# Neighbourhood attention: scaling of odd units on GpSimd, every fourth copy on ScalarE

### What does this kernel compute?

```python
def row(r):                      # one grid row of queries, 4 blocks of 16 columns
    ...
    s_loc = jnp.einsum('bjqhd,bjakhd->bhjqak', q_r, k_b).astype(jnp.float32) + bias.astype(jnp.float32)
    s_loc = jnp.where(valid[:, :, None, :], s_loc, neg).reshape(B, H, n_blk, NA_QCOLS, n_loc)
    s_ctx = jnp.einsum('bjqhd,bkhd->bhjqk', q_r, k_ctx).astype(jnp.float32)
    p = jax.nn.softmax(jnp.concatenate([s_loc, s_ctx], axis=-1), axis=-1).astype(v.dtype)
    ...
    o = (jnp.einsum('bhjqak,bjakhd->bjqhd', p_loc, v_b)
         + jnp.einsum('bhjqk,bkhd->bjqhd', p[..., n_loc:], v_ctx))
```

### What does the change do?

The scaling of odd units goes from ScalarE to GpSimd: `odd_rows(u)` multiplies `NA_ROWS[u % 6]` in place by column 3 of the unit's quarter of `stat`, spread over the 512 columns. GpSimd runs it for unit u-3 ahead of the bias of each even unit u from 4 on; the last two come behind the last bias. The semaphore `norm` becomes `norm_even` (ScalarE) and `norm_odd` (GpSimd). ScalarE keeps the scaling of even units, u-1 in odd steps, and behind it copies the turned rows of units 3, 7, 11 and so on, four steps late; VectorE leaves these copies out. `tc` becomes `turned` (VectorE) and `turned_fourth` (ScalarE), and TensorE waits for whichever copied the unit. VectorE's reciprocal of an odd unit waits for GpSimd's scaling of the unit four before, which reads the same column. ScalarE waits for the window values ahead of the stage.

```diff
--- before.py
+++ after.py
@@ -329,6 +329,12 @@
         def mla_turned(u):
             return (tmp_t if u % 4 < 2 else bias_t)[:, u % 2 * T:(u % 2 + 1) * T]
 
+        def turned_upto(u):
+            return u + 1 - (u + 1) // 4
+
+        def fourths_upto(u):
+            return (u + 1) // 4
+
         def head_of(u):
             return 2 * (u // 8) + u % 2, u // 2 % 4
         PM = view(big, 13312, 3, T)
@@ -483,7 +489,7 @@
         nfin = [dict(late, base=(4 + i) * KC, turn=5 + i, scaled_before=(5 + i) * KC) for i in range(2)]
         proj = st("proj", "done", "act", "dve")
         vn_landed = sem("window_values_landed")
-        ana = st("att_na", "s", "bias", "max", "exp", "inverse", "norm", "t", "tc", "pv", "oc")
+        ana = st("att_na", "s", "bias", "max", "exp", "inverse", "norm_even", "norm_odd", "t", "turned", "turned_fourth", "pv", "oc")
         amla = st("att_mla", "s", "max", "exp", "norm", "t", "tc", "pv", "oc")
         asw = st("att_sw", "s", "biased", "max", "norm", "t", "tc", "pv", "oc")
         lora = st("lora", "sq", "sq_used", "root", "normed")
@@ -1174,9 +1180,12 @@
                         lora_sums()
                 if 2 <= w < 16 + 2:
                     for u in (2 * w - 4, 2 * w - 3):
-                        pe.wait_ge(ana["norm"], u + 1)
+                        pe.wait_ge(ana["norm_odd" if u % 2 else "norm_even"], u // 2 + 1)
                         if u >= 2:
-                            pe.wait_ge(ana["tc"], u - 1)
+                            if (u - 2) % 4 == 3:
+                                pe.wait_ge(ana["turned_fourth"], fourths_upto(u - 2))
+                            else:
+                                pe.wait_ge(ana["turned"], turned_upto(u - 2))
                         for c in range(4):
                             last = nc.tensor.transpose(bank[:, 2 + u % 2, c * P:(c + 1) * P],
                                                        NA_ROWS[:, u % 6, c * P:(c + 1) * P], ident)
@@ -1184,7 +1193,9 @@
                 if w >= 3:
                     u = 2 * w - 6
                     h, j = head_of(u)
-                    pe.wait_ge(ana["tc"], u + 2)
+                    pe.wait_ge(ana["turned"], turned_upto(u + 1))
+                    if u >= 2:
+                        pe.wait_ge(ana["turned_fourth"], fourths_upto(u + 1))
                     if w == 3:
                         pe.wait_ge(lora["root"], 3)
                         pe.wait_ge(vn_landed, 16 * N_WINDOW_LOADS)
@@ -1926,7 +1937,8 @@
             def stat_col(u, i, n=1):
                 return stat[:, 16 * (u % 4) + i:16 * (u % 4) + i + n]
 
-            for i in range(NA_HEADS * N_BLK + 1):
+            act.wait_ge(vn_landed, 16 * N_WINDOW_LOADS)
+            for i in range(NA_HEADS * N_BLK + 4):
                 if i == 5:
                     act.wait_ge(lora["sq_used"], QR + 3)
                     act.wait_ge(lora["normed"], QR)
@@ -1935,11 +1947,17 @@
                     act.wait_ge(ana["max"], i + 1)
                     A(NA_ROWS[:, i % 6, :], NA_ROWS[:, i % 6, :], ACT.Exp, bias=stat_col(i, 0), scale=-1.0,
                       accum_out=stat_col(i, 2)).then_inc(ana["exp"], 1)
-                if i >= 1:
+                if i % 2 == 1 and i < NA_HEADS * N_BLK:
                     u = i - 1
                     act.wait_ge(ana["inverse"], u + 1)
                     A(NA_ROWS[:, u % 6, :], NA_ROWS[:, u % 6, :], ACT.Copy,
-                      scale=stat_col(u, 3)).then_inc(ana["norm"], 1)
+                      scale=stat_col(u, 3)).then_inc(ana["norm_even"], 1)
+                u = i - 4
+                if u >= 0 and u % 4 == 3:
+                    if u >= 4:
+                        act.wait_ge(ana["pv"], u // 2 - 1)
+                    act.wait_ge(ana["t"], u + 1)
+                    A(NA_TURNED[:, u % 4, :], bank[:, 3, :], ACT.Copy).then_inc(ana["turned_fourth"], 1)
 
 
             act.wait_ge(ana["oc"], NA_HEADS // 2)
@@ -2813,10 +2831,12 @@
                 if u == 0:
                     dve.wait_ge(vn_landed, 16 * N_WINDOW_LOADS)
                 dve.wait_ge(ana["t"], u + 1)
-                V.tensor_copy(NA_TURNED[:, u % 4, :], bank[:, 2 + u % 2, :]).then_inc(ana["tc"], 1)
+                V.tensor_copy(NA_TURNED[:, u % 4, :], bank[:, 2 + u % 2, :]).then_inc(ana["turned"], 1)
 
             def na_inverse(u):
                 dve.wait_ge(ana["exp"], u + 1)
+                if u % 2 == 1 and u >= 4:
+                    dve.wait_ge(ana["norm_odd"], (u - 4) // 2 + 1)
                 V.reciprocal(stat_col(u, 3), stat_col(u, 2)).then_inc(ana["inverse"], 1)
 
             for i in range(NA_HEADS * N_BLK + 8):
@@ -2829,7 +2849,7 @@
                 if i == 1:
                     dve.wait_ge(lora["sq"], QR + KVR)
                     V.tensor_tensor(SQ[:, 0, :], SQ[:, 0, :], SQ[:, 1, :], ALU.add).then_inc(lora["sq_used"], 1)
-                if 4 <= i < NA_HEADS * N_BLK + 4:
+                if 4 <= i < NA_HEADS * N_BLK + 4 and i % 4 != 3:
                     na_turned(i - 4)
                 if 1 <= i <= NA_HEADS * N_BLK:
                     na_inverse(i - 1)
@@ -3201,7 +3221,20 @@
             pool.wait_ge(consts_landed, 16)
             pool.wait_ge(vn_landed, 16 * N_WINDOW_LOADS)
             nc.gpsimd.memset(NA_BIAS[:, :, 256:512], 0.0)
-            for u in range(NA_HEADS * N_BLK):
+            def odd_rows(u):
+
+                pool.wait_ge(ana["inverse"], u + 1)
+                nc.gpsimd.tensor_tensor(NA_ROWS[:, u % 6, :], NA_ROWS[:, u % 6, :],
+                                        stat[:, 16 * (u % 4) + 3:16 * (u % 4) + 4].to_broadcast([P, S]),
+                                        ALU.mult).then_inc(ana["norm_odd"], 1)
+
+            for u in range(NA_HEADS * N_BLK + 2):
+                if u >= 4 and u % 2 == 0:
+                    odd_rows(u - 3)
+                if u == NA_HEADS * N_BLK:
+                    odd_rows(u - 1)
+                if u >= NA_HEADS * N_BLK:
+                    continue
                 h, j = head_of(u)
                 if u >= 2:
                     pool.wait_ge(ana["max"], u - 1)
```

### What does the profiler show before the change?

One profiled execution on the slowest core, in us unless ns is written; L12 is line 12 of the kernel. 1 busy time (PEld: TensorE's weight loads), 2 busy tenths in 40 slices (PEclk: granted clock), 3 DMA queues, 4 the chain that ended last, 5 costly groups with the idle time before them and its releaser, 6 DMA issues.

```text
span 2710.5 us, 31061 instructions
## 1 busy us (share of the span) xinstructions
PE 2678.6 (99%) x12346; PEld 2052.8 (76%) x12346; DVE 1318.8 (49%) x2582; ACT 513.8 (19%) x1179; POOL 844.9 (31%) x698
## 2 busy tenths in 40 slices
PE   8999999999999999999999999999999999999998
PEld 3655555556886478888888888985578888888887
DVE  7657555567227564334332345327463325544433
ACT  3100000004117361122000102116420011000012
POOL 0434343342313004402443432420044404444420
PEclk9999999999999999999999999999999999999999
DMA  6334333323220102222222221220012222222220
GB/s 260 128 113 137 108 113 115 98 78 137 94 55 19 55 1 78 86 78 81 91 94 78 93 94 63 82 91 18 32 63 93 78 78 93 92 79 93 80 100 32
DMA packets 58464, 233.85 MB, mean 86 GB/s; under 512 B 4944, under 2 KB 17104, under 8 KB 45008
## 3 DMA queue, kind: packets, MB, share of 16 engines
q1 hardware_dynamic: 47648, 196.17, 21.0%
q0 software_dynamic: 8352, 31.46, 3.5%
q10 hardware_dynamic: 2320, 4.24, 0.5%
HBM read 227.66 MB, written 2.10 MB: 85 GB/s over the span
## 4 chain that ended last, share of the span: by engine, by line
PE 61%; DVE 1%; ACT 0%; issue 0%; DVEq 0%; ACTq 0%
PE banks L799 42%; PE banks L714 11%; PE banks L792 2%; PE banks L850 1%; PE banks L1484 1%; PE banks L1421 1%; PE banks L1403 1%; PE banks L961 0%; PE banks L1486 0%; PE banks L1478 0%; PE banks L1359 0%; PE banks L1492 0%; PE banks L1462 0%; PE banks L765 0%; PE banks L766 0%; PE banks L1339 0%
## 5 line engine op out<-in xcount | busy, mean ns | idle before, releaser
L3169 POOL TENSOR_TENSOR big<-weight_ring 128x512 f32<-128x512 f32 (+2 forms) x125 | 151.7, 1214 | 1265.9 <-PE banks L799 671.4
L799 PE MATMUL banks<-big 128*128 128x256 f32 (+1 forms) x2096 | 533.7, 402 | 0.0
L799 PEld LDWEIGHTS banks<-big 128*128 128x128 f32 x2096 | 397.6, 190 | 104.0 <-DVE rpb_rows L2378 2.5
L799 PE MATMUL banks<-big,weight_ring 128*128 128x256 f32 (+1 forms) x1384 | 363.8, 407 | 0.0
L799 PE MATMUL banks<-normed,weight_ring 128*128 128x256 f32 (+1 forms) x1328 | 346.3, 404 | 1.7 <-issue 0.9
L799 PEld LDWEIGHTS banks<-big,weight_ring 128*128 128x128 f32 x1384 | 262.8, 190 | 75.2 <-DVE scratch_b L2384 0.7
L799 PEld LDWEIGHTS banks<-normed,weight_ring 128*128 128x128 f32 x1328 | 252.1, 190 | 69.1 <-issue 1.7
L3170 POOL TENSOR_TENSOR big<-weight_ring 128x512 f32<-128x512 f32 (+2 forms) x150 | 223.8, 1492 | 0.0
L714 PE MATMUL banks<-normed,weight_ring 128*128 128x256 f32 (+2 forms) x816 | 219.4, 424 | 3.6 <-ACT normed L1643 3.2
L799 PE MATMUL banks<-normed,big 128*128 128x256 f32 (+1 forms) x896 | 216.4, 389 | 0.0
L799 PEld LDWEIGHTS banks<-normed,big 128*128 128x128 f32 x896 | 170.2, 190 | 31.7
(11 more groups left out here) (497 smaller groups left out, 3505.9 us busy)
## 6 DMA issues: line engine op xcount, KB each, us to landing
weight_ring<-weights SPq DMA_DIRECT2D x144, 1024.0 KB, 4.8
rpb_rows<-w_ada POOLq DMA_DIRECT2D x28, 512.0 KB, 3.6
p_embed<-w_ada POOLq DMA_DIRECT2D x28, 512.0 KB, 3.6
weight_ring<-weights SPq DMA_DIRECT2D x16, 768.0 KB, 4.3
weight_ring<-weights SPq DMA_DIRECT2D x15, 512.0 KB, 3.6
big<-w_ada SPq DMA_DIRECT2D x2, 1536.0 KB, 11.0
residual<-xT SPq DMA_DIRECT2D x3, 1024.0 KB, 15.3
big<-w_ada SPq DMA_DIRECT2D x3, 1024.0 KB, 17.0
```

Of the source, the lines that this page charges most:

```text
L799: last = nc.tensor.matmul(z, stationary(p), moving(p), start=opens and p == 0, stop=p == kp - 1, skip_group_check=True)
L3169: T(w[2], a11, a21, ALU.subtract).then_inc(sums_c, 1)
```

### How fast was the old version?

| | |
|---|---|
| median of three runs | 2712.57 us (2712.44 to 2713.59) |
| the profiled execution, its own time | 2712.3 us |
| its span, first to last instruction | 2710.5 us |
| TensorE, busy | 2678.6 us (99%) |
| VectorE, busy | 1318.8 us (49%) |
| ScalarE, busy | 513.8 us (19%) |
| GpSimd, busy | 844.9 us (31%) |
| the attention stage, 817.6 to 872.1 | 54.5 us, TensorE busy 51.87 |
| mean granted clock of TensorE | 0.997 |

### What was predicted before the run?

TensorE, busy 99%, was taken to bound the kernel. Start +1.00 and GpSimd's loop over 13 pairs made +5.22 us by M(30); the end's +1.47 made +6.69, giving 2719 us, range 2716 to 2726.

### Did it help?

The edit hardly moved the run time (+0.18%).

| | before | changed |
|---|---|---|
| median | 2712.50 us (20 runs) | 2717.56 us (2716.59 to 2719.45, 20 runs) |
| ratio | | 1.0018, 95% interval 1.0012 to 1.0025 |
| profiled execution | 2712.3 us, span 2710.5 | 2717.48 us, span 2715.3 |
| attention, first scores to next stage | 817.55 to 872.86: 55.3 us | 817.41 to 877.90: 60.5 us |

The change costs 5.06 us of the median and 5.2 us of the profiled execution (4.8 of its span), and the stage alone is 5.2 us longer: all of it arises there. Unit u's maximum starts at M(u), as in the prediction.

A forecast was written before the change was run, and what follows sets the result against it.

The forecast's parts named there:

- the start: Attention stage's first units: bias of unit 4 waits behind GpSimd's scaling of unit 1, M(4) at 823.90 for 822.90, +1.00 us.
- M(4) to M(30): Middle of the attention stage: 13 pairs of units at 3.53 us each, 45.89 us, +4.22 over before.
- the end: Last units: unit 29's transposes wait for ScalarE's copy of unit 27, 4.18 us after M(30) instead of 2.71, +1.47.
- Which engine sets the pace before: Attention stage: TensorE sets the pace at 3.11 us a pair, VectorE follows, GpSimd has room; ceiling of gain 2.6 us.
- GpSimd's loop: Once per pair: maximum, copy, reciprocal, GpSimd's scaling, bias, next even maximum; 3.53 us against 3.11.
- the unknown price: GpSimd's 128x512 scaling by one spread column, shown by no row: taken as 1.23 us, bounds 0.73 and 2.24.
- Which loop leads: Attention stage, four units: GpSimd's scaling loop, 7.06 us, leads the loop of ScalarE's copies, 6.88, by 0.18.
- the copies' loop: ScalarE's copy of every fourth unit stands behind exponential and scaling, TensorE's transposes wait for it: 6.88 us per four units.
- second rival: Scaling under 1.14 us, so ScalarE's fourth copies lead: 3.44 us a pair, M(30) at 868.4, total 2717.9; chance 0.12.
- Contention: Rival: GpSimd's scaling costs more, 2726 or 2733, or VectorE's copies block the bias, 2724; chance 0.20, a quarter for blocking.
- The signs to look for: If right: about 3.5 us a pair, scaling 1.2 to 1.3, VectorE waiting some 0.8 for bias, next stage near 879.5.
- signs of being wrong: VectorE's waits still lead to TensorE's scores, scalings far from 1.23 us, or time lost outside the stage.

The follow-up runs named there:

- behind_alone: Changed kernel with GpSimd's scaling of unit u-3 put behind the even unit's bias and all copies of turned rows on VectorE; 2711.03 us, ratio 0.9997.
- both: Changed kernel with GpSimd's scaling put behind the even unit's bias and ScalarE's copy put ahead of its exponential; 2711.20 us, ratio 0.9996.
- scale_only: Changed kernel with all copies of turned rows on VectorE, GpSimd still scaling the odd units; 2714.54 us, ratio 1.0008.

### Why was the prediction right, and where it was not?

The sign, the range and the place were right: slower, in the stage alone, in a shift that the rest of the program keeps. The forecast of +6.7 us came out as +5.1: the start +0.70 for +1.00, M(4) to M(30) +3.13 for +4.22, the end +1.21 for +1.47. The loss is told from no change by its interval (0.12 to 0.25%), but 5.06 us is just under the 5.4 us that the prediction took as the least that could be told. That the median lies in the range is in part luck: the prediction had the wrong one of two loops lead, and is off by only 1.6 us because their lengths lie within a few per cent of each other. By its steps:

- **Which engine sets the pace before.** Right. behind_alone and both, which relieve VectorE or ScalarE without a new loop, win 1.2 us of the median at most, most of it at the start: behind it TensorE's 3.11 stays.
- **GpSimd's loop.** The loop is as described, and scale_only shows it by itself. Its size was wrong by one term, the unknown price of the scaling: 1.23 from start to start in the sum, 0.99 measured. Two smaller terms were off against each other: maximum to scaling 1.46 for 1.51, GpSimd's end to VectorE's start 0.13 for the estimated 0.06. Together 3.31 for 3.53. With a full second operand, the price that was taken, the loop measures 3.55.
- **Which loop leads.** This is the step that failed, and it follows from that price: the prediction had the copies' loop under GpSimd's by 0.18 us in four units (6.88 against 7.06), while it is over it by 0.24 (6.86 against 6.62). It was the prediction's second rival, "the scaling is cheap and ScalarE's fourth copies lead", decided where the scaling is under 1.14 us. That rival's 2717.9 stands beside 2717.56. The argument against it, that the bias's spread mask saves nothing, did not carry: a mask repeated in runs of 32 costs the full price, a single column does not.
- **The copies' loop.** Right: 6.88 predicted, 6.86 measured in the steady part. Its terms are each right to 0.1, and their errors cancel: scaling to copy 0.62 for 0.72, copy to transposes 0.71 for 0.66, transposes 0.56 for 0.51. One turn, M(10) to M(14), takes 7.18, which no term had. VectorE's four small copies of L2858 stand behind the maxima of units 8 to 11, and M(11) comes 1.64 after M(10) (833.78) in place of 1.34:

```profile
835.24 0.17 DVE L2858 COPY bias_mask<-consts_sb 32x32 f32<-32x32 f32 x1
...
835.42 0.69 DVE L2820 CUSTOM_DVE_ANT_0 big<-banks,p_embed 128x512 f32<-128x512 f32 x1
```

  So M(30) at 868.40, the very figure of the second rival, is luck too: up to M(8) the pace was GpSimd's 3.31, and this turn took back what that had won.
- **The start.** M(4) +1.00 predicted; 823.60 with the stage starting 0.14 earlier, so +0.84: 0.24 less by the scaling's price, and 0.08 more by GpSimd's end to VectorE's start, 0.14 here.
- **The end.** The transposes of unit 29 were put 4.18 after M(30) and came 4.11 after it (868.40 to 872.51), the next stage 5.39 behind them where the prediction kept 5.58 of the earlier trace rows. Together +1.21 for +1.47.
- **Contention.** None on the scalings: all 16 take 1040 to 1043 ns, with maxima and copies of VectorE beside them, and the copies from PSUM stay at 0.69. The Trainium skill, "SBUF — State Buffer", section "Who interferes with whom", lets a copy contend with GpSimd only in a two-port mode, and only when its operands meet that mode's conditions; the prediction left the conditions out, so its 2724 did not follow from that section. One pair of GpSimd's bias adds is long, in both kernels alike, beside VectorE's addition of two operands in SBUF; the second of the two takes 1442 ns, where the median is 729. That the addition is the cause is not shown, and the price is the same before and after:

```profile
819.36 2.13 POOL L3242 TENSOR_TENSOR p_embed<-rpb_rows,consts_sb 128x256 f32<-128x256 f32 x2 [36.38 <-DVE stat L2820]
...
819.92 0.98 DVE L2851 TENSOR_TENSOR scratch_a<-scratch_a 128x768 f32<-128x768 f32 x1
```

- **The signs to look for.** "VectorE waits for GpSimd's bias before each even maximum" holds for every second one (M(20), by the ends of scores and bias); the others wait for scores. So of the signs of being wrong two came in part: the waits that the trace names lead to TensorE's scores (12.1 us, 12 times), and the scaling is 0.99 for 1.23 from start to start. The next stage starts at 877.90, not near 879.5. The transposes of units 5, 9, 13 and on do wait for ScalarE's copies: 1.13 us before unit 5, 0.76 before unit 9, 0.44 in the steady part.

### What carries over to other kernels?

In a stage that several in-order engines turn together, an engine's idle share says little about what it can take over: write down every loop that a moved instruction closes, instruction by instruction with what stands ahead of it in its queue, and compare the loops with the pace of the bound engine. Here two moves onto engines that had time for them cost 5 us, and the same instructions at another place in the same queues cost nothing that can be measured. Where two loops lie within a few per cent of each other, one mis-sized term changes which of them leads, so give the second its own time.

### What did the runs show of the hardware that was not expected?

- GpSimd multiplying 128x512 in float32 by one column spread over 512 takes 1.04 us, by a full table 1.28 (from start to start 0.99 and 1.23).
- From the end of a GpSimd operation to the start of the VectorE operation that waits for it 0.13 to 0.14 us pass; from VectorE to GpSimd it is 0.09.
